# Router and shared-expert phase of a mixture-of-experts block: order of work per token tile, and no barrier before the expert loop

### Which function is being tuned?

```python
h = modulate(rmsnorm(x, norm_g[l, 2]), sh2, sc2)
x = x + g2 * rmsnorm(moe_ffn(h, *moe_params), norm_g[l, 3])

def moe_ffn(h, ...):
    scores = jax.nn.sigmoid((t @ w_router).astype(jnp.float32))
    sel = scores + router_bias.astype(jnp.float32)
    grp = lax.top_k(sel.reshape(T, N_GROUPS, N_EXPERTS // N_GROUPS), 2)[0].sum(-1)
    _, gidx = lax.top_k(grp, TOPK_GROUPS)
    ...
    _, eidx = lax.top_k(jnp.where(emask, sel, -jnp.inf), TOP_K)
    wts = jnp.take_along_axis(scores, eidx, axis=1)
    wts = wts / jnp.sum(wts, axis=-1, keepdims=True) * ROUTED_SCALE
    routed = routed_experts(t, eidx, wts.astype(t.dtype), w_gate, w_up, w_down)
    shared = swiglu(t, ws_gate, ws_up, ws_down)
    return (routed + shared).reshape(B, N, D)
```

### Which lines change?

- The scores of tiles 0 and 1 get their sigmoid as soon as both are there, and the choice for tile 0 runs on VectorE before the last residual; tiles 2 and 3 get a sigmoid each, straight from PSUM.
- The second tile's router product comes after the first half of the last projection instead of before it.
- The shared expert is cut into gate, up and down parts with three buffers, and these are placed around the router's and the list's products. One PSUM bank now holds both gate and up of a tile. Its last two down products come between the first products of the expert loop.
- Counts come before ranks, and the list products before the later shared parts.
- The barrier between the two blocks is gone. Each engine's loop program follows in the same block and waits for `bl_ok` (the list is ready); buffers move so that the two phases do not overlap, and the gather buffer is zeroed by GpSimd earlier.

The core of the diff; moved functions that stay the same are left out.

```diff
--- before.py
+++ after.py
@@ -958,11 +958,16 @@
         HP = pr(17408, 2048).rearrange("p (b n) -> p b n", b=2)
 
         FOLD = [ring(8768, 1024), ring(9792, 1024), ring(10816, 1024), ring(16384, 1024), ring(17408, 1024), ST[:, 0:1024], ST[:, 1024:2048]]
-        SHS = ST[:, 0:512].rearrange("p (b n) -> p b n", b=2)
-        SHH = ST[:, 512:1024].rearrange("p (b n) -> p b n", b=2)
-        SHT = ST[:, 1024:1536].rearrange("p (b c n) -> p b c n", b=2, c=2)
+        SHS = ST[:, 0:768].rearrange("p (b n) -> p b n", b=3)
+        SHH = ST[:, 768:1536].rearrange("p (b n) -> p b n", b=3)
+        SHT = ST[:, 1536:2048].rearrange("p (b c n) -> p b c n", b=2, c=2)
+        SQD = ST[:, 2048:2049]
+        SHBANK = (0, 1, 5, 5)
+
+        def sd_bank(i):
+            return 2 if i % 2 == 0 else 0
         SHY = pr(14336, 2048).rearrange("p (b n) -> p b n", b=2)
-        ZERO = pr(16384, 1024)
+        XB = pr(16384, 1024 * U).rearrange("p (u n) -> p u n", u=U)
...
-                for s in h_st_s:
-                    sp.wait_ge(s, 16 * TL // 2)
...
-            @block.gpsimd
-            def _(pool):
-                pool.wait_ge(zero_ok, 1)
...
-                pool.wait_ge(su_full, TL)
-                nc.gpsimd.memset(pr(0, 1024 * U), 0.0)
-                pool.wait_ge(sc_done, 32)
...
-                for i in range(2, TL):
-                    residual(i)
-                    h_transposed(i)
-                act.wait_ge(r_out, TL)
-                nc.scalar.activation(SC, SC, ACT.Sigmoid).then_inc(sc_ok, 1)
-                for i in range(TL):
-                    act.wait_ge(sg_full, i + 1)
-                    if i >= 2:
...
-                residual(2)
-                residual(3)
-                dve.wait_ge(yT_full, TL)
-                nc.vector.memset(ZERO, 0.0).then_inc(zero_ok, 1)
-                nc.vector.memset(GRP[:, 8:12], -BIG)
-                o(nc.vector.memset(RWL, -1.0))
-                dve.wait_ge(sc_ok, 1)
...
-                hidden(0)
-                router_tile(dve, o, 0)
-                router_tile(dve, o, 1)
-                hidden(1)
-                router_tile(dve, o, 2)
-                router_tile(dve, o, 3)
...
-                def shared(i):
-                    pe.wait_ge(hT_out, i + 1)
-                    pe.wait_ge(ld_sh, 48)
-                    if i == 0:
-                        pe.wait_ge(yT_out, TL)
-                    else:
-                        pe.wait_ge(hid_ok, i)
-                    for bank, w, done in ((0, SHG, sg_full), (1, SHU, su_full)):
-                        for k in range(KD):
-                            last = nc.tensor.matmul(PS[:, bank, 0:FF], HT2[:, k, i * P:(i + 1) * P], w[:, k, :], start=k == 0, stop=k == KD - 1)
-                        last.then_inc(done, 1)
...
-                project_y(2, 0)
-                transpose_h(0)
-                router(0)
-                project_y(2, 1)
-                transpose_y(3)
-                transpose_h(1)
-                router(1)
-                project_y(3, 0)
-                transpose_h(2)
-                router(2)
-                project_y(3, 1)
-                shared(0)
-                transpose_h(3)
-                router(3)
-                shared_down(0)
-                shared(1)
-                shared_down(1)
...
-                last.then_inc(cnt_full, 1)
-                shared(2)
-                pe.wait_ge(cmp_in, LEVELS - 1)
-                nc.tensor.matmul(PS[0:NE, 7, 1:2], const("le", NE)[:, 0:NE], CNT[0:NE, 0:1], start=True, stop=True).then_inc(pend_full, 1)
-                shared_down(2)
-                shared(3)
-                pe.wait_ge(cmp_ok, 1)
...
-                shared_down(3)
...
-        with nc.Block() as block:
...
+                sp.wait_ge(bl_ok, 1)
...
+                pool.wait_ge(hT_full, TL)
+                for s in h_st_s:
+                    pool.wait_ge(s, 16 * TL // 2)
+                nc.gpsimd.memset(pr(16384, 1024 * U), 0.0).then_inc(xb_zero, 1)
+                pool.wait_ge(xb_zero, 1)
+                for lo in (0, SMALL):
+                    pool.dma_start(y_dram[TRASH + lo:TRASH + lo + SMALL, :], XB[lo:lo + SMALL, 0]).then_inc(sc_done, 16)
+                pool.wait_ge(sc_done, 32)
+                pool.wait_ge(bl_ok, 1)
...
+                def scores_sigmoid(i):
+                    act.wait_ge(r_full, i + 1)
+                    nc.scalar.activation(SC[:, i], PS[:, 6, 0:NE], ACT.Sigmoid).then_inc(r_out, 1)
+
+                def shared_silu(i):
+                    act.wait_ge(su_full, i + 1)
+                    if i >= 3:
+                        act.wait_ge(hid_ok, i - 2)
+                    nc.scalar.activation(SHS[:, i % 3], PS[:, SHBANK[i], 0:FF], ACT.Silu).then_inc(ss_silu, 1)
...
+                h_transposed(1)
+                residual(2)
+                scores_raw(1)
+                act.wait_ge(r_out, 2)
+                nc.scalar.activation(SC[:, 0:2], SC[:, 0:2], ACT.Sigmoid).then_inc(sc_ok, 1)
+                nc.scalar.activation(SQD, const("eps"), ACT.Sqrt)
+                h_transposed(2)
+                residual(3)
+                scores_sigmoid(2)
+                h_transposed(3)
+                scores_sigmoid(3)
+                for i in range(3):
+                    shared_silu(i)
+                shared_out(0)
+                shared_out(1)
+                shared_silu(3)
+                shared_out(2)
+                shared_out(3)
+
+
...
+                residual(2)
+                nc.vector.memset(GRP[:, 8:12], -BIG)
+                o(nc.vector.memset(RWL[:, :, :, NE, :], -1.0))
+                dve.wait_ge(ld_rb, 16)
+                dve.wait_ge(sc_ok, 1)
+                router_tile(dve, o, 0)
+                residual(3)
+                router_tile(dve, o, 1)
+                dve.wait_ge(r_out, 3)
+                router_tile(dve, o, 2)
+                dve.wait_ge(r_out, 4)
+                router_tile(dve, o, 3)
+                shared_hidden(0)
+                shared_hidden(1)
+
+                dve.wait_ge(cnt_full, 1)
...
+                dve.wait_ge(cnt_full, 1)
...
                 for u in range(U):
                     one_hot(u, u, u + 1)
+                    if u == 0:
+                        shared_hidden(3)
                     indices(u, u + 1)
-                    if u == 0:
-
-                        for bank in (0, 4, 7):
-                            ins = nc.vector.memset(PS[:, bank, :], 0.0)
-                        ins.then_inc(cleared, 1)
+                dve.wait_ge(sT_out, TL)
+                dve.wait_ge(sd_out, 2 * TL)
+                for bank in (0, 4, 7):
+                    ins = nc.vector.memset(PS[:, bank, :], 0.0)
+                ins.then_inc(cleared, 1)
                 hidden(0, 1)
...
+                def shared_gate(i):
+                    pe.wait_ge(hT_out, i + 1)
+                    pe.wait_ge(ld_sh, 48)
+                    if i < 2:
+                        pe.wait_ge(yT_out, TL)
+                    elif i == 2:
+                        pe.wait_ge(x1_ok, TL)
+                    else:
+                        pe.wait_ge(hid_ok, 3)
+                    for k in range(KD):
+                        nc.tensor.matmul(PS[:, SHBANK[i], 0:FF], HT2[:, k, i * P:(i + 1) * P], SHG[:, k, :], start=k == 0, stop=k == KD - 1)
+
+                def shared_up(i):
+                    for k in range(KD):
+                        last = nc.tensor.matmul(PS[:, SHBANK[i], FF:2 * FF], HT2[:, k, i * P:(i + 1) * P], SHU[:, k, :], start=k == 0, stop=k == KD - 1)
+                    last.then_inc(su_full, 1)
+
...
+                project_y(2, 0)
+                transpose_h(0)
+                router(0)
+                project_y(2, 1)
+                transpose_y(3)
+                transpose_h(1)
+                project_y(3, 0)
+                router(1)
+                project_y(3, 1)
+                transpose_h(2)
+                shared_gate(0)
+                router(2)
+                shared_up(0)
+                transpose_h(3)
+                shared_gate(1)
+                router(3)
+                shared_up(1)
+                shared_gate(2)
+
+                pe.wait_ge(msk_ok, TL)
+                pe.wait_ge(r_out, TL)
+                for i in range(TL):
+                    last = nc.tensor.matmul(PS[0:NE, 7, 0:1], MSK[:, i], const("ones")[:, 0:1], start=i == 0, stop=i == TL - 1)
+                last.then_inc(cnt_full, 1)
+                for i in range(TL):
...
+                last.then_inc(rank_full, 1)
+                shared_up(2)
+                pe.wait_ge(cmp_in, LEVELS - 1)
+                nc.tensor.matmul(PS[0:NE, 7, 1:2], const("le", NE)[:, 0:NE], CNT[0:NE, 0:1], start=True, stop=True).then_inc(pend_full, 1)
+                shared_down(0)
+                pe.wait_ge(cmp_ok, 1)
...
+                nc.tensor.matmul(PS[0:1, 7, 3 + 4 * LIST:4 + 4 * LIST + NE], CNT[0:NE, 0:1], const("lt", NE)[:, 0:NE + 1], start=True, stop=True).then_inc(list_full, 1)
```

(157 more changed lines are left out.)

275 lines of the change are left out of this document (75 added, 200 removed).

### What does the profiler show before the change?

The page is one execution under the profiler, slowest core; times in us unless marked ns, Lnnn a source line. Parts: engine busy times, 40 slices in busy tenths (PEclk is TensorE's granted clock), DMA queues, the critical chain, the costliest instruction groups (busy, mean ns, idle before and its releaser), DMA issues. The chain is left out here.

```text
span 1451.6 us, 22120 instructions
## 1 busy us (share of the span) xinstructions
PE 1267.2 (87%) x6198; PEld 737.2 (51%) x6199; DVE 558.7 (38%) x1941; ACT 307.0 (21%) x618; POOL 207.9 (14%) x174
## 2 busy tenths in 40 slices
PE   2899999999189698686999999988999999989881
PEld 2584444443179445464555554544555555645450
DVE  2240322423678773523333333333333333333333
ACT  4200101001454122211222121212122122221212
POOL 0000000000020000001222222222222222222221
PEclk9889999999589899787999998999999999989996
DMA  9411233332020610614999999999769999999984
GB/s 353 178 58 45 72 116 116 129 120 99 0 102 1 231 68 30 255 62 154 365 335 376 340 345 365 369 361 342 243 173 319 312 320 335 349 370 362 364 253 142
DMA packets 83740, 324.09 MB, mean 223 GB/s; under 512 B 7912, under 2 KB 7984, under 8 KB 66808
## 3 DMA queue, kind: packets, MB, share of 16 engines
q1 hardware_dynamic: 62312, 264.79, 48.2%
q0 software_dynamic: 18816, 53.49, 15.7%
q10 hardware_dynamic: 2576, 5.33, 1.0%
HBM read 290.80 MB, written 32.78 MB: 223 GB/s over the span
## 5 line engine op out<-in xcount | busy, mean ns | idle before, releaser
L559 PE MATMUL PS<-RING 128*128 128x512 f32 x480 | 210.8, 598 | 1.6 <-DMA RING<-in_w_in 1.6
L1642 PE MATMUL PS<-RING,PR 128*64 128x256 f32 x1664 | 199.9, 395 | 0.4 <-issue 0.4
L1678 PE MATMUL PS<-RING,PR 128*128 x384 | 170.7, 597 | 0.0
L559 PEld LDWEIGHTS PS<-RING 128*128 128x128 f32 x480 | 91.0, 192 | 118.8 <-issue 118.8
L1642 PEld LDWEIGHTS PS<-RING,PR 128*64 128x64 f32 x1664 | 118.8, 142 | 58.7 <-issue 8.3
L1513 POOL DMA_INDIRECT y_rows<-PR,IDX x51 | 80.2, 1573 | 313.1 <-DVE IDX L1583 295.7
L1627 PEld LDWEIGHTS PS<-RHS,PR 128*128 128x128 f32 x632 | 82.5, 200 | 70.3 <-issue 70.3
L1650 PE MATMUL PS<-RING,PR 128*64 128x512 f32 x408 | 104.7, 635 | 12.3 <-issue 6.6
L1678 PEld LDWEIGHTS PS<-RING,PR 128*128 128x128 f32 x384 | 71.1, 190 | 80.4 <-issue 80.4
L1534 ACT COPY PR<-PS 128x512 f32<-128x512 f32 x154 | 82.7, 589 | 86.9 <-PE PS L1633 72.8
L1577 DVE TENSOR_SCALAR PR<-TOK,CT 128x1 f32<-128x1 f32 x76 | 16.1, 212 | 211.1 <-DMA y_rows<-PR,IDX 211.1
(11 more groups left out here) (293 smaller groups left out, 1286.4 us busy)
## 6 DMA issues: line engine op xcount, KB each, us to landing
RING<-in_w_gate SPq DMA_DIRECT2D x64, 1024.0 KB
RING<-in_w_up SPq DMA_DIRECT2D x64, 1024.0 KB
RING<-in_w_down SPq DMA_DIRECT2D x64, 1024.0 KB
RING<-in_w_mod SPq DMA_DIRECT2D x12, 2048.0 KB, 8.9
RING<-in_w_in SPq DMA_DIRECT2D x8, 2048.0 KB, 8.0
RING<-in_w_out SPq DMA_DIRECT2D x1, 3072.0 KB, 11.5
X<-in_x ACTq DMA_DIRECT2D x1, 2048.0 KB, 10.8
PR<-mod_rows SPq DMA_DIRECT2D x4, 512.0 KB, 7.6
```

The costliest lines, as they stand in the source:

```text
L559: last = nc.tensor.matmul(full, hT_tile(i, k), w[:, k, :], start=k == 0, stop=k == KD - 1)
L1642: last = nc.tensor.matmul(out_c, XBT[:, u, k, 0:SMALL], WSLOT[:, 3 * s:3 * s + 2, k * FF + c * P:k * FF + (c + 1) * P], start=k == 0, stop ...
L1678: last = nc.tensor.matmul(PS[:, 0, :], XBT[:, u, k, :], WSLOT[:, bass.ds(slot, 2), k * FF:(k + 1) * FF], start=k == 0, stop=k == KD - 1)
```

### How long did it take before?

| what | value |
|---|---|
| median time, 3 runs | 1454.48 us (1451.66 to 1455.74) |
| span of the profiled execution | 1451.6 us |
| PE busy | 1267.2 us, 87% of the span |
| DVE busy | 558.7 us, 38% |
| ACT busy | 307.0 us, 21% |
| HBM read and written | 290.80 MB and 32.78 MB, mean 223 GB/s |

### What was expected?

A serial path between PE, ACT and DVE was taken to bound the stretch from 520 us to the first expert product. 30.8 idle - 10 staying + 4 by clock = 25 us, so 1454.5 - 25 = 1429.5 us, range 1421 to 1441.

### Did it help?

The kernel now needs 2.9% less time.

The changed kernel takes 1410.22 us (median of 4 runs, 1405.8 to 1411.75), the kernel before 1454.73 us beside it: a ratio of 0.9706, 95% interval 0.9683 to 0.973. The prediction was 1429.5 us with a range of 1421 to 1441; the gain is 44.5 us where 25 were forecast.

The account below looks back on a forecast made before the run.

Parts of the forecast that it names:

- a steadier PE may give about 4 us by its clock: Between 520 us and the first expert product: PE kept steadily busy gains about 4 us by its clock.
- its three windows: Profile windows of 80, 56 and 14 us from 520 us: PE works 65.53, 44.24 and 9.46 us, clock 0.86, 0.90, 0.50.
- The idle term: From 520 us to the first expert product PE idles 30.8 us; the change fills it, perhaps 10 us stay.
- The projection ahead of the router product: Last projection no longer behind the second router product and its waits; its residual starts about 7 us earlier than 575.78.
- The choice for tile 0: Expert choice for the first tile fits into the 12.75 us that DVE idled before the last residual.
- The list's lead is given back: Deferred down products and PSUM clearing now precede the first gate and up product, giving back much of the list's lead.
- three of the four shared tiles: List products at 644.60 stood behind three of the four shared tiles; now behind about two.
- a share of 3.65 us: Before the first one-hot copy: the barrier's share of the 3.65 us there goes.
- The strongest way to slower: Expert loop, some 750 us, at lower clock when entered without pause; 4% costs 30 us, giving 1460; any slowdown over 0.3%: 0.03.

Follow-up runs that it names:

- run 1: The kernel before, order untouched, with 100 dummy TensorE products where PE waited between last residual and second token selection: 1447.24 us, ratio to before 0.9983.

### Why was the prediction wrong?

The forecast was 1429.5 us (1421 to 1441); the kernel took 1410.2. The direction and the place were right; one term of the sum, the gain by TensorE's clock, was far too small.

**The main cause.** From the second tile's transposes of `h` to the first expert product the change took the phase from 120.1 to 81.1 us. 20.6 us of that is idle time of TensorE that work now fills, and 18.4 us is busy time: the same products ran faster, since the granted clock was 1.00 throughout, where it had been 0.90, 0.75, 0.84 and 0.66 in the four stretches of the phase before. The expert loop only moved forward (783.8 us from its first product to the end before, 782.6 after).

**The step that failed: "a steadier PE may give about 4 us by its clock".** It gave 18.4 us. For 14.5 us of them, those behind the fourth tile's transposes, it is shown and not only argued that this was the clock and that the pauses caused it. With the old order of work and 69 dummy products in TensorE's waits, the kernel before took 1441.0 us in place of 1449.0 (ratio 0.994, 0.9918 to 0.9962). Its clock rose from 0.75 and 0.84 to 1.00 in the two stretches behind the first dummies, 84.3 us became 73.0, and its own products there took about 14 us less busy time. One of these stretches holds no dummy at all: the same 126 products, with the same 1.47 us of idle time, took 25.9 us in place of 30.8. The other 3.9 us lie ahead of the fourth tile's transposes, where dummies stood only at the very end. They are read from rows: all three profiles of the old order (two of them with dummies later on) have slow rows there (a router product of 3.67 or 3.68 us, half projections of 8.59 to 8.93; granted clock 0.90, 0.87 and 0.86), and none of the six profiles of the new order (1.89 us, 7.03 to 7.09, granted clock 1.00). In the changed kernel with all experts chosen late, TensorE paused 10.5 us and the three rows behind the pause took 11.3 us; the same wait filled with dummies left them at 6.7 us. In these two filled kernels nothing but TensorE work was added, and the clock behind it rose: from 0.75 and 0.84 to 1.00 in the first, from 0.57 to 1.00 in the second.

**The size stood in the trace before.** The prediction named the clock of its three windows (0.86, 0.90 and 0.50) but gave no working for the 4 us. The same windows give an estimate: if the clock was the same in busy and in idle time, full clock would take 14%, 10% and 50% off the 65.53, 44.24 and 9.46 us of busy time, 9.2 + 4.4 + 4.7 = 18.3 us. The rows say nearly as much: a router product took 3.68 and 3.67 us beside one of 2.00; the half projection 8.59 beside 7.08; transposes 1.84 beside 1.09; the first shared down part with its transposes 6.87 beside 4.14; shared gate and up 9.94 beside 7.07; three token selections some 1.84 each beside 1.05 in the loop; the gathered rows' transposes 1.95 beside 1.04. The excess of these alone is 1.7 + 1.7 + 1.5 + 0.8 + 2.7 + 2.9 + 2.4 + 0.9 = 14.6 us. With 14.6 in place of 4 the same sum gives 1419 us. The rest of the way to 1410 is 3.8 us of busy time that this list leaves out (2.1 of them in the counts and ranks, 5.2 us before and 3.1 after), 1.6 us ahead of the phase, 1.2 us behind it, and 2.7 us by which the medians differ more than the profiled spans. No run ties these last three to the change.

**The idle term was right.** 30.8 us of idle time were read, from 520 us to the first expert product, and 10 were expected to stay; after the change it was 107.17 - 97.05 = 10.1 us from the same place.

**The projection ahead of the router product: right.** The last residual was expected 7 us earlier and came 9.7 us earlier (566.09 against 575.78), 1.6 of them from ahead of the phase. The stretch up to the fourth tile's transposes shrank by 8.1 us, 4.2 of idle time and 3.9 of busy time. The choice for tile 0, expected to fit into VectorE's wait for that residual, did: 3.81 us of the wait were left behind it.

**The list's lead is given back: right in kind, too large in size.** The prediction expected "much" of the lead to go to the deferred down products and the clearing of banks. The list is ready 46.4 us earlier and the first expert product comes 40.7 us earlier, so 5.7 us were given back, about an eighth. The prediction also undercounted what stood before the list products in the old order: it said three of the four shared tiles, and the rows show all four gate and up parts and three down parts; afterwards three and one.

**Which part of the order carries it.** Undone one at a time in the changed kernel, the phase grew by 14.4 us with the experts chosen after the last score (median 1427.4 us), by 11.4 us with the list products behind the shared parts (1423.7 us), and by 7.8 us with the barrier back (1417.6 us). Part of the growth is slower products right behind the new pause: 4.6 of the 14.4 us, 2.7 of the 11.4 and 2.7 of the 7.8. In the last two another 1.7 us are slow products ahead of any edited line. The barrier, for which the prediction allowed a share of 3.65 us, is the smallest of the three. The order of projection and router product was not undone; the 8.1 us of its stretch are read from the traces, and the parts need not add up. The three medians come from two sets of runs other than the changed kernel's own, so the phase, not the total, is what compares them.

**The strongest way to slower did not come.** The prediction put a clock 4% lower, in a loop entered without a pause, at 30 us; the granted clock of the loop was 0.97 before and 0.98 after.

### What carries over to other kernels?

A pause of TensorE can be paid twice, in its own length and in slower products behind it: here the products of the phase cost nearly as much extra (18 us, at granted clocks of 0.90, 0.75, 0.84 and 0.66) as the pauses that were removed (21 us). Before sizing a change of order, compare rows of the same shape in the touched stretch, fast against slow; their excess belongs into the sum. Here, where the new order left no pause above 1.64 us in the phase, the granted clock was 1.00 and the busy time fell by 18.4 us. A check on it is busy time multiplied by the share of the clock that was missing: 18.3 us here, where 18.4 were measured. To test whether a slow row is a matter of clock, fill the wait ahead of it with dummy products of measured length: the order stays, and what changes in the rows behind them is the clock (0.57 to 1.00 behind the wait for the masks); but size them by a row of the same form, or they outlast the wait and hide what they gain, as in run 1, where a dummy took 0.23 us and not 0.13.

### What did the runs show of the hardware that was not expected?

- A dummy product of 128x128 in float32 took 0.23 us each in a long row of them (88 records in 9.99 us, two to a product), while a transpose of the same size took 0.13 us (8 in 1.04 us): the assumption of 0.13 made the first dummies too long.
- The clock also fell where the last pause was no longer than in a run in which it stayed up. With the barrier back, and with the list products late, rank products and the shared up product took 3.09 and 4.74 us, and 3.00 and 4.83 us, behind a pause of 0.59 and 0.61 us, ahead of any edited line; the changed kernel's own profile had 2.44 and 3.67 us behind 0.60 us. The granted clock over these rows and the counts ahead of them was 0.79 in both and 1.00 in the changed kernel's. The second tile's router product, in the old order and with the same code up to it, took 3.68, 3.67 and 2.00 us in three profiles, at granted clocks of 0.50, 0.50 and 1.00, each time behind a pause of 1.10 us. Why it differs stays open. So a profile of one execution can carry 1 to 2 us of this, and a difference of that size is not read from it.
- The time of an unchanged kernel spread about as much as the effects in question: the kernel before took 1443.9 to 1458.1 us within one set of 13 runs. The cut of the phase at equal events told kernels apart that the totals did not.
